# Where the modulation groups 4 to 11 of a two-block transformer kernel form their weighted sums

## What was changed

The weight of groups 4 to 11 no longer goes through TensorE. GpSimd loads it in quarters of 128 x 2 x 512 words into two buffers that lie in parts of the arena unused at the time (for groups 4 to 6 the second gate's place, from group 7 on the places of the indexer's queries and of the rotated heads). VectorE multiplies each 128 x 512 slice by its column of silu(c) and adds it to an accumulator, two slices per quarter. TensorE only sums the accumulator over the partitions, against ones. A quarter's load waits until the quarter two before it is used up; that of group 7 also waits for the transposes of the DSA keys. The biases of the two gates are broadcast by load into the gates' place, and VectorE adds the sum to them. The sums of groups 10 and 11 move behind the first feed-forward loop, and 15 holding matmuls instead of 10 stand before the norm of the feed-forward part. In the diff, cut to its core, "..." marks what is left out.

```diff
 EARLY_MODS = (2, 0, 3)
-SIDE_MODS = (4, 5, 6)
-SIDE = 2
+POOL_MODS = range(4, 12)
 FIRST_PAIR = (2, 1, 2, 1, 2)
...
+    def dve_mod(m, *quarters):
+        return [dict(kind="dve mod", m=m, q=q) for q in quarters or range(4)]
+
     def mod_sum(m):
...
          [mod_sum(3) + mod_row(1, 0), mod_row(1, 1)])
-    part("qi", 0, 1, 2, [evac("qi"), mod(4, 0)])
-    part("ki", 0, 0, 1, [mod_row(4, 0), evac("ki"), mod(4, 1)])
-    part("qb", 0, 0, 2, [mod_row(4, 1), [dict(kind="kir")], mod(5, 0)], [[dict(kind="tp", stage="kiu", g=0)], []])
-    part("qb", 0, 1, 2, [mod_sum(4), tgroup("qi", 2), tgroup("ki", 1), mod_row(5, 0), evac("qb"), mod(5, 1)])
-    part("kb", 0, 0, 2, [mod_row(5, 1), mod(6, 0)])
-    part("kb", 0, 1, 2, [mod_sum(5), tgroup("qb", 2), mod_row(6, 0), evac("kb"), mod(6, 1)], [index[0], [], index[1], index[2]])
+    part("qi", 0, 1, 2, [evac("qi")])
+    part("ki", 0, 0, 1, [evac("ki"), dve_mod(4, 0, 1)])
+    part("qb", 0, 0, 2, [dve_mod(4, 2, 3), [dict(kind="kir")]], [[dict(kind="tp", stage="kiu", g=0)], []])
+    part("qb", 0, 1, 2, [tgroup("qi", 2), tgroup("ki", 1), evac("qb")])
+    part("kb", 0, 0, 2, [dve_mod(5, 0, 1)])
+    part("kb", 0, 1, 2, [tgroup("qb", 2), evac("kb"), [dict(kind="gt bias")], dve_mod(5, 2, 3)],
+         [index[0], [], index[1], index[2]])
     rot = [[dict(kind="rot", tt=tt)] for tt in range(TT)] + [[dict(kind="rot scale")]]
-    part("vb", 0, 0, 2, [mod_row(6, 1)], [[], index[3], index[4], index[5] + rot[0]])
-    part("vb", 0, 1, 2, [mod_sum(6), evac("vb")], [rot[1], index[6], index[7], rot[2]])
+    part("vb", 0, 0, 2, [dve_mod(6, 0, 1)], [[], index[3], index[4], index[5] + rot[0]])
+    part("vb", 0, 1, 2, [evac("vb"), dve_mod(6, 2, 3), mod_sum(4)], [rot[1], index[6], index[7], rot[2]])
     steps = attention([dict(b="moba", h=h, tt=tt) for h in range(NH) for tt in range(TT)])
...
     part("ga", 1, 0, 2, [topk(0, 2)], inside[2])
-    part("ga", 1, 1, 2, [evac("ga", 1), topk(0, 3), mod(7, 0)], inside[3])
-    part("qa", 0, 0, 2, [mod_row(7, 0), mod(7, 1), topk(1, 0)])
-    part("qa", 0, 1, 2, [mod_row(7, 1), evac("qa"), mod(8, 0)])
-    part("ka", 0, 0, 2, [mod_sum(7), mod_row(8, 0), mod(8, 1), topk(1, 1)])
-    part("ka", 0, 1, 2, [tgroup("qa", 2), mod_row(8, 1), evac("ka"), mod(9, 0)])
-    part("va", 0, 0, 2, [mod_sum(8), mod_row(9, 0), mod(9, 1), topk(1, 2), topk(1, 3)])
-    part("va", 0, 1, 2, [tgroup("ka", 2), mod_row(9, 1), evac("va")], held=True)
+    part("ga", 1, 1, 2, [evac("ga", 1), topk(0, 3), mod_sum(5)], inside[3])
+    part("qa", 0, 0, 2, [topk(1, 0)])
+    part("qa", 0, 1, 2, [evac("qa")])
+    part("ka", 0, 0, 2, [topk(1, 1)])
+    part("ka", 0, 1, 2, [tgroup("qa", 2), evac("ka"), mod_sum(6)])
+    part("va", 0, 0, 2, [topk(1, 2), topk(1, 3), dve_mod(7)])
+    part("va", 0, 1, 2, [tgroup("ka", 2), evac("va")], held=True)
     steps = attention([dict(b="dsa", h=h, tt=tt) for h in range(NH) for tt in range(TT)])
...
     part("gb", 1, 0, 2, [tgroup("o", 4)[:2]], inside[2], pieces=True)
-    part("gb", 1, 1, 2, [evac("gb", 1), tgroup("o", 4)[2:]])
+    part("gb", 1, 1, 2, [evac("gb", 1), tgroup("o", 4)[2:], dve_mod(8)])
     add("sigmoid")
-    part("bb", 0, 0, 1, [mod(10, 0)])
-    part("ba", 0, 0, 1, [evac("bb", 0), mod_row(10, 0), mod(10, 1)])
-    part("bb", 1, 0, 1, [mod_sum(9), mod_row(10, 1), hold(7, 4), evac("ba", 0), evac("bb", 1), tgroup("merged", 4)[:2]])
-    add("mod_a", norm=1, half=0)
-    by_token_tile("ba", 1, 0, 1, behind=mod(11, 0))
-    part("out1", 0, 0, 2, [mod_row(11, 0), mod(11, 1)], [tgroup("merged", 4)[2:], mod_sum(10)])
-    part("out1", 0, 1, 2, [mod_row(11, 1), evac("out1", 0)])
+    part("bb", 0, 0, 1, [mod_sum(7)])
+    part("ba", 0, 0, 1, [evac("bb", 0), dve_mod(9)])
+    part("bb", 1, 0, 1, [mod_sum(8), hold(7, 4), evac("ba", 0), evac("bb", 1), tgroup("merged", 4)[:2]])
+    by_token_tile("ba", 1, 0, 1, behind=dve_mod(10))
+    part("out1", 0, 0, 2, [mod_sum(9), dve_mod(11)], [tgroup("merged", 4)[2:], []])
+    part("out1", 0, 1, 2, [evac("out1", 0)])
     part("out1", 1, 0, 2)
...
     add("square")
-    plan.extend(mod_sum(11) + hold(10, 4))
+    plan.extend(hold(15, 4))
+    add("mod_a", norm=1, half=0)
     add("scale_x", norm=1)
...
     add("then split", unit=len(units) - 3)
-    ffn(0, "f0", 1, then=2)
+    ffn(0, "f0", 1, then=2, behind=mod_sum(10) + mod_sum(11))
     begin_glu("f1", 2, FIRST_PAIR[1], frees=3)
...
-        if entry[0] == "mod" and entry[1] in SIDE_MODS:
-            r = -1 - number("side")
-        else:
-            r = number("early") if entry[0] == "mod" and entry[1] in EARLY_MODS else EARLY + number("ring")
+        r = number("early") if entry[0] == "mod" and entry[1] in EARLY_MODS else EARLY + number("ring")
         raw[r] = entry
...
         hf = pq
+        ones = c_act[:, 0:4, :].rearrange("p a b -> p (a b)")
+        pool_in = [[sig[:, tt, 1, :].rearrange("p (k n) -> p k n", k=2) for tt in range(TT)],
+                   [qi_t.rearrange("p a t -> p (a t)").rearrange("p (k n) -> p k n", k=2), ro]]
         rows1, rows2 = glu_s[:, 0, 0:P], glu_s[:, 0, P:2 * P]
...
                 k = item["kind"]
+                if k == "gt bias":
+                    pool.wait_ge(sem("t_done"), find["tg", "mrow", (1, 3)] + 1)
+                    for i5, m in enumerate((2, 5)):
+                        pool.dma_start(gt[:, i5, :], A["b_mod"][0:1, m * D:(m + 1) * D].to_broadcast([P, D])).then_inc(sem("gt_bias"), 16)
+                if k == "dve mod":
+                    m, q = item["m"], item["q"]
+                    if m == 4 and q == 0:
+                        pool.wait_ge(sem("t_done"), find["tg", "mrow", (1, 1)] + 1)
+                        pool.memset(ones, 1.0).then_inc(sem("ones_ready"), 1)
+                    if m == 7 and q == 0:
+                        pool.wait_ge(sem("ix_done"), 8)
+                        pool.wait_ge(sem("t_done"), find["tg", "ka", 1] + 1)
+                    if 4 * (m - 4) + q >= 2:
+                        pool.wait_ge(sem("piece_used"), 4 * (m - 4) + q - 1)
+                    pool.dma_start(pool_in[m >= 7][q % 2], w_mod[:, 2 * q:2 * q + 2, 512 * m:512 * m + 512])\
+                        .then_inc(sem(f"pool_full{q % 2}"), 16)
                 if k == "square":
...
                        .then_inc(sem("c_ready"), 1)
+                    act.activation(c_col[:, :], bank[5][:, 0:KT], ACT.Silu).then_inc(sem("c_ready"), 1)
                 if k == "split":
...
                         act.dma_start(gains[:, i, :], A[g].to_broadcast([P, HD])).then_inc(sem("gains_full"), 16)
-                    act.dma_start(b_row[0:1, :], A["b_mod"][0:1, 2 * D:3 * D]).then_inc(sem("b_row_full"), 16)
                     act.dma_start(const[:, C_COSH:], A["const"][:, C_COSH:]).then_inc(sem("tables_full"), 16)
...
                     elif st in ("ga", "gb"):
+                        if st == "gb":
+                            act.wait_ge(sem("piece_used"), 4 * 3)
                         for tt in range(TT):
...
                 if k == "sigmoid":
-                    act.wait_ge(sem("o_ready"), 2 * NH * TT)
-                    act.dma_start(b_row[0:1, :], A["b_mod"][0:1, 5 * D:6 * D]).then_inc(sem("b_row_full"), 16)
                     for c_ in range(2):
...
                 else:
+                    wait_group(dve, find["tg", "sum", 6 * how + 4 + nb])
                     g = gt[:, how, 512 * nb:512 * nb + 512]
...
                     dve.wait_ge(sem("cols_ready"), 1)
+                if k == "dve mod":
+                    m, q = item["m"], item["q"]
+                    a = acc[:, m % 2, :]
+                    if q == 0:
+                        dve.wait_ge(sem("t_done"), find["tg", "sum", m - 2 if m >= 6 else (3, 1)[m - 4]] + 1)
+                        dve.wait_ge(sem("c_ready"), 2)
+                    dve.wait_ge(sem(f"pool_full{q % 2}"), 16 * (2 * (m - 4) + q // 2 + 1))
+                    for kk in range(2):
+                        kt = 2 * q + kk
+                        w = pool_in[m >= 7][q % 2][:, kk, :]
+                        if kt == 0:
+                            tick.step(dve.tensor_scalar(a, w, c_col[:, 0:1], None, ALU.mult))
+                        elif kk == 0:
+                            tick.step(dve.scalar_tensor_tensor(a, w, c_col[:, kt:kt + 1], a, ALU.mult, ALU.add))
+                        else:
+                            ins = dve.scalar_tensor_tensor(a, w, c_col[:, kt:kt + 1], a, ALU.mult, ALU.add)
+                            ins.then_inc(sem("piece_used"), 1)
+                            dve.wait_ge(sem("piece_used"), 4 * (m - 4) + q + 1)
                 if k == "mod_a":
...
                         if which in (2, 5):
-                            dve.tensor_copy(gt[:, which // 3, 512 * (g % 2):512 * (g % 2) + 512], b[:, :]).then_inc(free, 1)
+                            gv = gt[:, which // 3, 512 * (g % 2):512 * (g % 2) + 512]
+                            dve.wait_ge(sem("gt_bias"), 16 * 2)
```

(35 more changed lines are left out.)

## The program it belongs to

```python
        mod = jax.nn.silu(c) @ w_mod[l] + b_mod[l]
        sh_m, sc_m, gt_m, sh_f, sc_f, gt_f = [m[:, None, :] for m in jnp.split(mod, N_MOD, axis=-1)]

        h = rms_norm(x, g_mix_norm[l]) * (1.0 + sc_m) + sh_m
        proj = h @ w_in[l]
...
        x = x + gt_m * (merged @ w_out[l])

        h = rms_norm(x, g_ffn_norm[l]) * (1.0 + sc_f) + sh_f
        g_ff, u_ff = jnp.split(h @ w_gate_up[l], 2, axis=-1)
        x = x + gt_f * ((jax.nn.silu(g_ff) * u_ff) @ w_down[l])
```

## Baseline

| quantity | value |
|---|---|
| time, median of 3 runs | 1503.77 us (1503.14 to 1507.26) |
| span of the profiled execution | 1501.4 us |
| TensorE matmul busy | 1458.0 us (97%) |
| TensorE weight load busy | 1164.5 us (78%) |
| VectorE busy | 850.9 us (57%) |
| ScalarE busy | 689.9 us (46%) |
| GpSimd busy | 36.2 us (2%) |
| TensorE's share of the chain that ended last | 87% |
| DMA, mean over the span | 180 GB/s |
| 1 MB load of modulation weight outside the ring, issue to landing, median | 7.7 us |
| VectorE busy from 100 to 150 us and from 150 to 200 us | 37.40 us, 38.59 us |
| DMA rate from 100 to 150 us and from 150 to 200 us | 123 GB/s, 255 GB/s |

### Profiler output for the unedited kernel

One profiled execution on the slowest core, in us unless ns is written; L12 is line 12 of the kernel. 1 busy time (PEld: TensorE's weight loads), 2 busy tenths in 40 slices (PEclk: granted clock), 3 DMA queues, 4 the chain that ended last, 5 costly groups with the idle time before them and its releaser, 6 DMA issues.

```text
span 1501.4 us, 18041 instructions
## 1 busy us (share of the span) xinstructions
PE 1458.0 (97%) x6944; PEld 1164.5 (78%) x6944; DVE 850.9 (57%) x1032; ACT 689.9 (46%) x875; POOL 36.2 (2%) x53
## 2 busy tenths in 40 slices
PE   6999999999999999999999999999999988999998
PEld 3657686788888888888888888788888865788887
DVE  2677765654556545556754545466455667655443
ACT  2444453444344443454454344654434675554432
POOL 0010100000000000000000000100000020000000
PEclk9999999999999999999999999999999999999999
DMA  9763845565554655546556565555655530356561
GB/s 335 275 211 112 280 169 175 173 212 190 176 194 140 224 191 175 194 142 223 173 185 190 182 196 177 167 170 192 192 176 193 185 101 1 113 170 194 184 192 73
DMA packets 187880, 270.11 MB, mean 180 GB/s; under 512 B 8350, under 2 KB 134118, under 8 KB 187816
## 3 DMA queue, kind: packets, MB, share of 16 engines
q1 hardware_dynamic: 186448, 267.01, 54.3%
q10 hardware_dynamic: 1208, 1.94, 0.5%
q0 software_dynamic: 160, 0.26, 0.2%
HBM read 268.15 MB, written 1.05 MB: 179 GB/s over the span
## 4 chain that ended last, share of the span: by engine, by line
PE 87%; DVE 5%; ACT 3%; DMA 2%; issue 2%; SPq 0%; POOL 0%; DVEq 0%; ACTq 0%
PE bank L1772 26%; PE bank L1774 26%; PE bank L1773 26%; PE bank L1802 2%; DVE w_lo_ring L1284 2%; ACT w_hi_ring L940 1%; PE bank L1910 1%; PE bank L1939 1%; PE bank L2090 1%; DMA raw_ring<-in_w_out_dram 1%; DMA raw_ring<-in_w_in_dram 1%; DMA arena<-in_w_mod_dram 1%; PE bank L1993 1%; PE bank L1922 0%; PE bank L2069 0%
## 5 line engine op out<-in xcount | busy, mean ns | idle before, releaser
L1284 DVE TENSOR_TENSOR w_lo_ring<-raw_ring,w_hi_ring 128x2048 fp32r<-128x2048 f32 (+1 forms) x228 | 518.3, 2277 | 412.3 <-ACT w_hi_ring L1227 329.6
L1772 PE MATMUL bank<-w_hi_ring,h_hi 128*128 128x512 f32 x1360 | 543.4, 400 | 5.1 <-issue 1.8
L1774 PE MATMUL bank<-w_hi_ring,h_lo 128*128 128x512 f32 x1360 | 531.4, 391 | 0.0
L1773 PE MATMUL bank<-w_lo_ring,h_hi 128*128 128x512 f32 x1360 | 530.7, 390 | 0.0
L1227 ACT ACTIVATE w_hi_ring<-raw_ring 128x2048 fp32r<-128x2048 f32 x158 | 302.6, 1915 | 295.5 <-PE bank L1774 292.2
L1772 PEld LDWEIGHTS bank<-w_hi_ring,h_hi 128*128 128x128 f32 x1360 | 255.8, 188 | 73.2 <-issue 22.3
L1774 PEld LDWEIGHTS bank<-w_hi_ring,h_lo 128*128 128x128 f32 x1360 | 255.7, 188 | 55.1
L1773 PEld LDWEIGHTS bank<-w_lo_ring,h_hi 128*128 128x128 f32 x1360 | 256.2, 188 | 49.4
L1772 PE MATMUL bank<-w_hi_ring,f_hi 128*128 128x512 f32 (+1 forms) x456 | 177.0, 388 | 0.0
L1774 PE MATMUL bank<-w_hi_ring,f_lo 128*128 128x512 f32 (+1 forms) x456 | 176.0, 386 | 0.0
L1773 PE MATMUL bank<-w_lo_ring,f_hi 128*128 128x512 f32 (+1 forms) x456 | 175.7, 385 | 0.0
(11 more groups left out here) (257 smaller groups left out, 877.7 us busy)
## 6 DMA issues: line engine op xcount, KB each, us to landing
raw_ring<-in_ffn_w_gate_up_dram SPq DMA_DIRECT2D x176, 512.0 KB
raw_ring<-in_ffn_w_down_dram SPq DMA_DIRECT2D x44, 1024.0 KB
raw_ring<-in_w_in_dram SPq DMA_DIRECT2D x22, 1024.0 KB
raw_ring<-in_w_gate_up_dram SPq DMA_DIRECT2D x44, 512.0 KB
arena<-in_w_mod_dram SPq DMA_DIRECT2D x12, 1024.0 KB, 7.7
raw_ring<-in_w_mod_dram SPq DMA_DIRECT2D x12, 1024.0 KB
raw_ring<-in_w_down_dram SPq DMA_DIRECT2D x11, 1024.0 KB
raw_ring<-in_conv_w_in_dram SPq DMA_DIRECT2D x16, 512.0 KB
```

The costliest lines, as they stand in the source:

```text
L1284: dve.tensor_tensor(w_lo[:, u % RING, 0:words], raw[:, r % RING, 0:words], w_hi[:, u % RING, 0:words].bitcast(F32), ALU.subtract).then_inc ...
L1772: pe.matmul(dst, hi, whi, start=start, stop=False)
L1773: pe.matmul(dst, hi, wlo, start=False, stop=False)
L1774: return pe.matmul(dst, lo, whi, start=False, stop=stop)
```

## Expected

TensorE, busy 97% of the span, was taken to bound the kernel. About 27 us removed against 24 us of charges (8 + 9 + 5 + 2) gave about 1501 us, range 1489 to 1514 us.

## On the chip

Change in run time: +4.1%.

| | kernel before | changed kernel |
|---|---|---|
| time, median | 1505.47 us (1503.14 to 1507.26) | 1567.56 us (1565.63 to 1568.56) |
| span of the profiled execution | 1501.4 us | 1564.8 us |
| TensorE's idle time (span less busy) | 1501.4 - 1458.0 = 43.4 us | 1564.8 - 1455.3 = 109.5 us |
| VectorE busy | 850.9 us | 892.0 us |
| mean granted clock of TensorE | 0.995 | 0.969 |

The ratio is 1.041, with a 95% interval of 1.0384 to 1.0437: the change makes the kernel 62 us slower, against a forecast of 1501 us with a range of 1489 to 1514 us.

The account below looks back on a forecast made before the run.

Parts of the forecast that it names:

- 27 us taken from TensorE: Groups 4 to 11: matmuls 17.1 us, their waits 2.3 us, bias instructions 4.5 us and some microseconds of switching leave TensorE.
- 24 us of new waits: Charges for VectorE's new role: group 6 8 us, group 7 9 us, groups 8 to 11 5 us, groups 4 and 5 2 us.
- What TensorE got rid of: TensorE bounds the kernel, so what is taken from it, about 27 us, shortens the time almost one for one.
- 3 us that no row showed: On TensorE: some microseconds of switching, counted on top of matmuls, waits and bias instructions to reach about 27 us.
- two places: Group 6, waiting for group 4's sum, charged 8 us; group 7, waiting for key transposes and loads, charged 9 us.
- everything else: Groups 8 to 11, standing as whole groups too, charged 5 us; groups 4 and 5 charged 2 us.
- Group 5: Groups 4 and 5 together were charged 2 us.
- Group 6: First quarter waits for group 4's sum: VectorE loses 4 to 5 us, the rotation comes about 7 us later; charged 8 us.
- Group 7: Loads hold VectorE from 187 to about 198 us, ahead of the split and the row maximum; charged 9 us.
- Groups 8 to 11: They stand as whole groups too, charged 5 us; in the strongest slower case they cost 14 us.
- The load's own time: Group 7: 4 to 5 us per half megabyte; strongest slower case 7.7 us each, 1515 us; chance of slower 0.36.
- room for 44 us: VectorE gets 64 operations at 0.69 us, 44 us less eight additions; it has room on average but works in order.

## Afterwards

### Why the prediction was wrong

The prediction was that the change would leave the kernel about where it was: 27 us taken from TensorE, 24 us of new waits given back, 1501 us. It measured 1567.56 us against 1505.47 us.

**The main cause is VectorE standing in its queue for loads and for one sum, with what TensorE needs behind it.** With VectorE's 64 new operations cut to 8 columns and all loads and waits kept, 39.4 of the 62 us remained; with the operations in full and nearly all waits taken away, 13.7 us remained. Compared pair by pair, the waits are worth 48 to 50 us, and the step from 8 to 512 columns 23 to 24 us. TensorE's idle time grew from 43.4 to 109.5 us. Tried one by one, the late sum is worth 8.3 us and the late load of group 5 is worth 11.7 us; for groups 4 and 7 to 10 the place of each wait is read from the trace, and none was moved alone.

**What TensorE got rid of was sized right as busy time and too high as gain.** I summed 17.1 us of matmuls, 2.3 us of their waits, 4.5 us of bias instructions and 3 us that no row showed, 27 us. With the new work cut to 8 columns and its waits taken away, TensorE's busy time was 20.5 us below the kernel before, but the kernel was only 10.6 us faster, as its idle time rose by 12 us. VectorE still had 64 short operations there. The longest of the new waits in that run is 4.7 us, ahead of the exponentials behind group 7's place, where the kernel before had none: eight short operations are 1.8 us of it, and the rest fits modulation matmuls that had kept TensorE busy beside VectorE and are gone. That is argued from the trace and was not tried.

**The new waits were named in kind but under-sized by a factor of about three, and this is the step that failed.** I charged two places with 17 us and everything else with 7 us, 24 us in all. TensorE's waits behind groups 4 to 10 come to 68.6 us, and each of the seven has one. The 24 us was to cover what VectorE is held by its new operations as well as by its waits: next to the 10.6 us that the kernel gained with 8 columns and without the waits, both together cost 72.7 us.

- Group 5 was charged together with group 4 at 2 us, and cost most: 16.1 us of TensorE's wait at the index products. I had read VectorE's order and the buffers' order, but not GpSimd's. It issues the loads, and in its own queue the third quarter's load stood behind the scaling of the keys, which itself waits for a reduction by VectorE: GpSimd stood 15.81 us before the scaling at 96.28 us. The load went out at 99.34 us, over 14 us after its buffer was free. With the loads of that group's last two quarters issued earlier the kernel took 1553.96 us against 1503.55 us, a loss of 50.4 us in place of 62.1. This is how a circle through three in-order engines is read: VectorE reduces, GpSimd scales and then issues, VectorE waits for the load. The Trainium skill, DMA: Bandwidth & Descriptors, section "Anatomy of one DMA — SWDGE (gpsimd) path", says that a semaphore wait for a transfer is taken on the issuing sequencer before dispatch. The trace agrees: GpSimd itself stood 141.5 us in 24 waits for the loads' buffers to be used up, up to 35.6 us at a time.
- Group 6 was charged 8 us, for its wait for group 4's sum and the rotation behind it. The trace has VectorE waiting 6.4 us and TensorE 9.5 + 2.6 us, and with the sum one linear part earlier the kernel took 1557.36 us against 1503.55 us, a loss of 53.8 us in place of 62.1. Mechanism and size were near.
- Group 7 was charged 9 us. TensorE waited 15.1 us. VectorE was held from 211.1 to 223.7 us, 12.6 us against the 11 us forecast, of which 2.67 + 3.00 + 0.93 us were waits for loads. The hold was sized well; its price was not. Before the change the split, the row maximum and the exponential came just in time: TensorE's next transpose started at 192.89 us without a wait. Behind a hold they come on top of it, and TensorE had nothing else to do.
- Groups 8 to 11 were charged 5 us. TensorE waited 6.2 us behind group 8, 5.0 behind group 9 and 8.3 behind group 10, 19.5 us together. In each, VectorE is held 10 to 11 us (258.75 to 268.88 us for group 8) ahead of a split, and the low parts or the gated outputs come behind that.

**The load's own time was not the mistake.** I took 4 to 5 us per half megabyte; the 32 loads took 3.8 to 7.2 us from issue to landing, 5.2 us at the median. The same page and section of the Trainium skill gives a fit of about 2.0 us plus the bytes over 436 GB/s, from which I work out an estimate of 3.2 us; this case's loads, which ran beside those of the weight ring, took longer, and the measured number decides. VectorE stood 9.9 us for the load that went out late in group 5, 6.67 us of it while the load was under way; with the load issued earlier VectorE did not wait for it at all.

**The work was priced by the average, not by the place.** VectorE's busy share of 57% seemed to leave room for 44 us. The operations took 46 us. Of the 31 us by which they are longer than on 8 columns, 23 to 24 us came through to the end; what the other 15 us cost was not tried. The trace offers a reason: four or eight of them in a row (3 or 6 us) stand directly ahead of a split, a rotation or a row maximum that TensorE was about to need. That the added work alone starves TensorE fell as the main cause and stands as the second.

**The slow clock went along with the waits and is not what they cost.** The granted clock fell to 0.69 between 98 and 140 us, a mean over its two levels of 1.2 and 2.4 GHz, after TensorE had stood idle. It shows in TensorE's busy time: with the same 6818 matmul instructions it is 17.8 us longer than with the new operations on 8 columns and their waits taken away (1455.3 against 1437.5 us; granted clock 0.969 against 0.992). With TensorE kept occupied in the waits by added matmuls the granted clock rose from 0.969 to 0.988 and the kernel took 1569.33 us against 1505.25 us, no less than the changed kernel. Two groups of those matmuls ran late and added up to 13.2 us of their own, so the price of the slow clock is not nothing: by where the two kernels stand in the first block, I estimate 2.7 to 7.6 us. That is well below 17.8 us, which fits waits that end when VectorE gets there: a faster TensorE mostly waits longer for it. What the last 5 us after the first block are made of stays open.

### What to carry to other kernels

When work moves from a bound engine to one with room, price each piece at the place where it stands: ask what the bound engine next needs from the receiving engine, and add the full length of the block, waits included, ahead of it. Follow every new wait through the queue of the engine that releases it, and a load through the queue of the engine that issues it: a free buffer is no use while the issuer stands at something else. Loads and sums that only need a slot in time are cheap to move: issuing two loads earlier gave back 11.7 us here, and one sum earlier 8.3 us.

### What the runs showed of the hardware

The granted clock can be raised a long way for little where TensorE waits for another engine: from 98 to 140 us it went from 0.69 to 0.96, with TensorE's busy time there going from 17.0 to 36.7 us, and TensorE's next work behind those waits began 3.0 us earlier (131.62 against 134.60 us). I had expected 10 to 20 us from the whole. And an operation of VectorE on 8 columns still takes 0.23 us against 0.75 us on 512 columns, so cutting the work to a sixty-fourth leaves a third of its time in the queue.
